# Gate projections of a hybrid decoder layer as plain fp32 matmuls inside the loop over cached blocks

## The chip, the cores and the metric

One core of a Trainium2 chip runs the whole layer. The metric is the device time of one execution in microseconds (us), the median of several runs. Engines are named as the profile names them: PE (TensorE, matmuls), PEld (its weight loads), DVE (VectorE), ACT (ScalarE), POOL (GpSimd), SP (SyncE, which here issues every DMA). PSUM has eight banks, which PE writes and DVE and ACT read.

## What is computed

One step of a one-layer decoder trunk for 512 prompt tokens and 8 samples of 8 new tokens, so T = 576 rows of D_MODEL = 1024. What matters of the reference:

```
xn   = rmsnorm(x) * ln1                          # (576, 1024)
proj = xn @ w_in                                 # q,k,v | RWKV columns | 2 x 1024 gate columns
a = moba(q, k, v, paged cache of 8 x 4096 rows)  # block-sparse attention, 8 heads of 64
b = rwkv7(RWKV columns, state)                   # time mixing, 8 heads of 64
merged = sigmoid(gate_a) * (a @ w_br_a) + sigmoid(gate_b) * (b @ w_br_b)
h = x + merged @ w_o
y = final_norm(h + convffn(rmsnorm(h)))
```

The two gates are 2 x 1024 output columns with K = 1024: 16 products of a 128-column weight tile (512 KB) with all 576 rows, each over 8 K slices of 128.

## The kernel before

Activations lie with features on the partitions and tokens along the free axis. The program is written out engine by engine; each engine runs its list in order and waits for semaphores. It has four stretches in time:

- **0 to 205 us**: norms of x, the projections for q, k, v and the RWKV columns, the preparation of the RWKV rows `rw` (20 rows of 576 columns: R, K, V, AL, BE, four head pairs each).
- **205 to 651 us**: the loop of STEPS = 68 steps over the cached blocks of the samples, four pairs of samples with 17 steps each (`PER`). At each step PE turns the probabilities (`turn_step`, L1052, T below), multiplies them with the cached values (`pv_step`, L1071, P), and multiplies queries with the next block's keys (`qk_step(i+1)`, L1038, Q). Between them lie the RWKV recurrence, 8 chunks of 64 tokens and one stage for the samples (157 stages, `chunk_stage`), and the prompt's attention (48 parts, `attention`). A planner, `layout`, gives each of these one of four places in a step, the even ones for chunk stages and the odd ones for either kind, by weights in units of work. The order in a step is T, part 0, part 1, P, Q, part 2, part 3. The chain through a step is Q, DVE row maximum (L1973), ACT exp (L1372), T, ACT copy of the turned block (L1399), P, ACT copy of the result (L1380).
- Each step reads one 2 MB block of keys and values from the cache by four DMAs (L588) into a ring of three slots (RING = 3). SP waits, before it issues the fill f, for the P that read the slot last. SP runs in order: whatever stands behind such a wait waits with it.
- **651 to 804 us**: the gate projections (`gate_part`), the branch projections (`branches`), and the merged sum; then w_o, the up-projection, convolution and down-projection until 1296 us.

Dense products are "split": x and w are each cut into a high part and a rest in the fp32r format, and `split_product` (L668) makes three products of the parts, each in two halves of 288 columns. So a K slice costs 6 matmuls, and each weight tile costs one ACT copy (L1278) and one POOL subtraction (L1574). For the gates, x is split anew on ACT and DVE in steps 61 to 64. `GATE_AT` puts the first gate product and the second into the last four steps; the other 14 follow the loop, two for each c of 0 to 7, then `branches(c)`. DVE multiplies a gate's sum by the row norm rs (`gate_out`, L2180), ACT takes the sigmoid (L1495), and DVE multiplies it with the branch (L2229). Of ACT's functions the loop uses exp above all; where a function of another set follows, an ACT_TABLE_LOAD stands in front of it (14 in the whole program).

The order at the end of the loop is:

```
for c in range(NG):
    if c + 1 < NG:
        gate_part(c + 1, 0, 0, KT)
        ...
            gate_part(c + 1, 1, 0, KT)
    branches(c)
```

Of the kernel before, what the change touches and what calls it, by code (L numbers as in the profile page):

```python
# [58 lines left out]
ARENA = 52944  # L59
# [3 lines left out]
W_OUT = W_GATE + 3 * NG  # L63
# [187 lines left out]
def fill_behind(i):  # L251
# [8 lines left out]
STATES_IN, STATES_OUT, X_IN, GATES_IN = (fill_behind(i + 1) for i in (LAST_UNIT, SAMPLE_END, SAMPLE_END + 1, LAST_CHUNK))  # L260


GATE_AT = {(STEPS - 4, 2): (0, 0, 3), (STEPS - 3, 0): (0, 3, 4), (STEPS - 3, 2): (0, 4, 7), (STEPS - 2, 0): (0, 7, 8), (STEPS - 2, 2): (1, 0, 3),
           (STEPS - 1, 0): (1, 3, 4), (STEPS - 1, 2): (1, 4, 8)}


def gate_products(c, s):

    if s < 2:
        return 4 * c - 1 + s if c else 1 + s  # L270
    return 4 * c + (8 - s if c + 1 < NG else 6 - s)


def gate_tile(c, s):

    return 3 * c + s
# [7 lines left out]
def build(nc, xin, kvcache, pages, s0t, sshift, sconv, pvec, consts, lora, w_in, w_br, w_o, w_up, w_down,  # L284
          yT, kT_out, v_out, vs_out, wkvp, tsh_out, conv_out, wkvs):
    ctx = ExitStack()
    with ctx:  # L287
# [70 lines left out]
        R, K, V, AL, BE = (rw[:, 4 * i:4 * i + 4, :] for i in range(5))  # L358
        wad = view(36608, T)
# [38 lines left out]
        rs = take(T)  # L398
        op = view(22016, OPS, P)
# [96 lines left out]

        def heads():
# [8 lines left out]
        w_a, w_g, w_u, w_d = sems("w_in", 4), sems("w_gate", 3), sems("w_up", 4), sems("w_down", 4)  # L506
# [23 lines left out]
        ga_mm, m_done, ga_sig, gn_rc = sem("gate_mm"), sem("m_done"), sem("gate_sigmoid"), sem("gn_inverse")  # L530
        ga_free = sems("gate_free", 4)
# [6 lines left out]
        N_STORES = 8  # L538
# [5 lines left out]
        def _(e):  # L544
# [69 lines left out]
            for c in range(1, NG):  # L614
                for s in range(2):
                    e.wait_ge(ga_mm, gate_products(c - 1, s))
                    e.dma_start(wrg[s], w_in[c + (26 + 8 * s)]).then_inc(w_g[s], 16)
                if c > 1:
                    e.wait_ge(ga_mm, gate_products(c - 2, 2))
                e.dma_start(wrg[2 + c % 2], w_br[c]).then_inc(w_a[3] if c % 2 else w_g[2], 16)  # L620

            for i in range(KT):
                if i < 4:
                    e.wait_ge(ga_mm, gate_products(*((NG - 1, 0), (NG - 1, 1), (NG - 2, 2), (NG - 1, 2))[i]))
                elif i >= 4:
                    e.wait_ge(o_mm, i - 3)
# [1752 lines left out]
```

## Time and profile before

| | us |
|---|---|
| median of 3 runs | 1295.76 |
| lowest and highest of the runs | 1293.63, 1299.85 |
| profiled execution, span from first to last instruction | 1295.7 |
| PE busy in the span | 1208.9 (93%) |
| DVE, POOL, ACT busy | 699.0, 421.5, 414.1 |
| span of the loop over cached blocks | 205 to 651 |
| end of the loop to the end of the last branch | 651 to 804 |

The profiled execution's span and the median of the runs agree within 0.1 us; no time outside the span is reported. PE is busy nearly all the time in the dense stretches, with the DMA engines a quarter used; in the loop PE has small gaps in each step and the DMA engines are nearly full. The share of busy time is the sum of these two kinds of stretch, so the views by stretch are the ones to read.

### The profile page before, as it was taken

The numbers are of one execution on the slowest core, as the hardware profiler recorded it, in microseconds if no ns is written. First come the engines' busy times: TensorE is split into PE (matmuls) and PEld (weight loads), VectorE is DVE, ScalarE is ACT, GpSimd is POOL, SyncE is SP. The second block draws the span as 40 slices with busy tenths as digits, with TensorE's granted clock in tenths as the row PEclk, the third lists the DMA queues.
The fourth block names the chain that finished last, engine by engine and source line by source line (L and its number), as shares of the span: only waits on it lengthen the run. The fifth ranks groups of instructions, "written<-read, shape, count | busy, mean of one in ns | idle before, by whom it ended". The sixth has DMA issues, their size and how long they took to land. (4 is left out here: it accounts for less than half of the span.)

```text
span 1295.7 us, 33349 instructions
## 1 busy us (share of the span) xinstructions
PE 1208.9 (93%) x14384; PEld 1100.2 (85%) x14384; DVE 699.0 (54%) x1076; ACT 414.1 (32%) x773; POOL 421.5 (33%) x299
## 2 busy tenths in 40 slices
PE   6999998998999899987789999999999999999996
PEld 6998996666766677645679999999999999999995
DVE  6457895344555554584562223248777877760002
ACT  5142331332333233322532221334343433342110
POOL 3334453011101110110133333635555555563440
PEclk9999997999999999999889999999999999999998
DMA  5232216988898789789722222222222222222211
GB/s 215 96 102 74 73 52 237 347 331 326 297 365 322 293 327 350 272 283 380 295 66 82 82 82 82 82 93 82 82 82 82 82 82 83 96 87 90 90 58 74
DMA packets 57254, 216.32 MB, mean 167 GB/s; under 512 B 6609, under 2 KB 6994, under 8 KB 56338
## 3 DMA queue, kind: packets, MB, share of 16 engines
q1 hardware_dynamic: 57106, 214.17, 46.4%
q8 instruction: 114, 1.87, 0.6%
q14 instruction: 34, 0.28, 0.1%
HBM read 207.78 MB, written 6.37 MB: 165 GB/s over the span
## 5 line engine op out<-in xcount | busy, mean ns | idle before, releaser
L668 PE MATMUL ps<-buffer_at 128*128 128x288 f32 (+2 forms) x5760 | 775.2, 297 | 5.9 <-POOL buffer_at L1574 5.9
L668 PEld LDWEIGHTS ps<-buffer_at 128*128 128x128 f32 x5760 | 769.7, 190 | 12.0 <-POOL buffer_at L1574 6.6
L1574 POOL TENSOR_TENSOR buffer_at<-buffer_at 128x1024 fp32r<-128x1024 f32 (+1 forms) x118 | 312.6, 2651 | 410.7 <-ACT buffer_at L1278 410.1
L1278 ACT ACTIVATE buffer_at<-buffer_at 128x1024 fp32r<-128x1024 f32 (+1 forms) x118 | 129.7, 1101 | 356.1 <-PE ps L668 197.8
L1626 POOL TENSOR_TENSOR buffer_at<-buffer_at 128x256 f32<-128x256 f32 x45 | 40.2, 923 | 330.3 <-DVE buffer_at L1873 330.3
L1071 PE MATMUL ps<-buffer_at 128*32 128x128 f32 x2048 | 73.0, 281 | 14.0 <-ACT buffer_at L1399 7.1
L1973 DVE TENSOR_REDUCE buffer_at<-ps 128x1 f32<-128x256 f32 (+1 forms) x68 | 28.0, 412 | 105.3 <-PE ps L1038 105.1
L1038 PE MATMUL ps<-buffer_at 128*32 128x256 f32 x1024 | 72.5, 395 | 8.0 <-DMA buffer_at<-in_kvcache 4.5
L2272 DVE SCALAR_TENSOR_TENSOR buffer_at<-buffer_at 128x592 f32<-128x592 f32 x44 | 70.9, 1611 | 15.3 <-ACT buffer_at L1548 15.3
L1071 PEld LDWEIGHTS ps<-buffer_at 128*32 128x32 f32 x2048 | 54.0, 112 | 23.6 <-issue 11.3
L2304 DVE TENSOR_TENSOR buffer_at<-buffer_at,ps 128x576 f32<-128x576 f32 x8 | 6.0, 755 | 112.6 <-PE ps L668 112.6
L1372 ACT ACTIVATE buffer_at<-ps,buffer_at 128x256 f32<-128x256 f32 (+1 forms) x68 | 31.6, 465 | 92.5 <-DVE buffer_at L1973 92.3
L2260 DVE TENSOR_TENSOR buffer_at<-ps,buffer_at 128x512 f32<-128x512 f32 x44 | 30.4, 691 | 47.6 <-PE ps L668 47.5
L1038 PEld LDWEIGHTS ps<-buffer_at 128*32 128x32 f32 x1024 | 34.1, 113 | 23.7 <-issue 14.4
L879 PEld LDWEIGHTS ps<-buffer_at 64*64 64x64 f32 x1152 | 39.2, 143 | 13.8 <-issue 9.7
L879 PE MATMUL ps<-buffer_at 64*64 64x64 f32 x1152 | 43.8, 230 | 4.9 <-DVEq L1863 2.6
L2283 DVE TENSOR_TENSOR buffer_at<-buffer_at 128x64 f32<-128x64 f32 x22 | 46.8, 2127 | 0.0
L1380 ACT ACTIVATE buffer_at<-ps 128x128 f32<-128x128 f32 x68 | 18.9, 277 | 80.2 <-PE ps L1071 75.2
L1888 DVE TENSOR_TENSOR buffer_at<-buffer_at,ps 128x512 f32<-128x512 f32 x42 | 28.8, 686 | 26.6 <-PE ps L898 26.4
L1548 ACT ACTIVATE buffer_at<-buffer_at 128x592 f32<-128x592 f32 x44 | 38.3, 869 | 11.0 <-DVE buffer_at L2262 11.0
L2180 DVE TENSOR_TENSOR buffer_at<-ps,buffer_at 128x576 f32<-128x576 f32 x16 | 12.1, 757 | 54.9 <-PE ps L668 54.8
L890 PEld LDWEIGHTS ps<-buffer_at 64*64 64x64 f32 x672 | 23.4, 136 | 20.6 <-issue 11.6
(254 smaller groups left out, 1320.1 us busy)
## 6 DMA issues: line engine op xcount, KB each, us to landing
buffer_at<-in_kvcache SPq DMA_DIRECT2D x256, 512.0 KB, 6.2
buffer_at<-in_w_up SPq DMA_DIRECT2D x44, 512.0 KB, 3.5
buffer_at<-in_w_in SPq DMA_DIRECT2D x42, 512.0 KB, 3.5
buffer_at<-in_w_down SPq DMA_DIRECT2D x16, 704.0 KB, 4.1
buffer_at<-in_w_br SPq DMA_DIRECT2D x8, 512.0 KB, 3.5
buffer_at<-in_w_o SPq DMA_DIRECT2D x8, 512.0 KB, 3.5
buffer_at<-in_xin SPq DMA_DIRECT2D x4, 576.0 KB, 7.1
buffer_at<-in_xin SPq DMA_DIRECT2D x1, 2304.0 KB, 10.6
```

Of the source, the lines that this page charges most:

```text
L668: ins = e.matmul(out, lhs, rhs[:, cols], start=(start and i == 0), stop=(stop and i == 2))
L879: i = e.matmul(ps[r, k % 3, j * 256 + hp * C:j * 256 + (hp + 1) * C], lhs[r, hp, :], right, start=True, stop=True)
L1038: m_ = e.matmul(ps[32 * hp:32 * hp + 32, 7, 0:BLK], qbd[:, (2 * p + s) * HP + hp, :], kvring[slot_of(f)][:, 2 * s:2 * s + 2, hp * PAGE:(hp ...
L1071: m_ = e.matmul(ps[32 * hp:32 * hp + 32, 6, 0:P], pT[i % 2][:, k, 32 * hp:32 * hp + 32], kvring[slot_of(f)][:, k, WA + hp * P:WA + (hp + 1 ...
L1278: e.activation(hi[:, :, :], raw, ACT.Copy).then_inc(w_hi, 1)
L1372: e.activation(pe_[i % 2][:, 0:w], ps[:, 7, 0:w], ACT.Exp, bias=low[p % 2][:, j:j + 1], scale=-1.0, accum_out=esum[p % 2][:, j:j + 1]).the ...
L1548: e.activation(cc[s], cu[s][:, 2:594], ACT.Identity, bias=pcol("cb", col), scale=pcol("cw2", col)).then_inc(up_c0, 1)
L1574: e.tensor_tensor(lo[:, :, :], raw, hi[:, :, :], ALU.subtract).then_inc(w_lo, 1)
L1626: i = e.tensor_tensor(amt[:, l, :, :], aa[:, 1, :, :], mone("lvl", 128 + 64 * l), ALU.mult)
L2260: e.tensor_tensor(cu[s][:, 2:514].rearrange("p (h n) -> p h n", h=2), ps[:, 2 * s:2 * s + 2, 0:256], rs[:, 0:512].rearrange("p (h n) -> p ...
L2272: ln.did(e.scalar_tensor_tensor(out=cc[s], in0=cu[s][:, 1:593], scalar=pcol("cw1", col), in1=cc[s], op0=ALU.mult, op1=ALU.add))
L2283: e.tensor_tensor(hh[:, j, SEQ:T].rearrange("p (b n) -> p b n", b=DB), cc[s][:, 512:592].rearrange("p (b n) -> p b n", b=DB)[:, :, 2:10], ...
```

## The change

The 16 gate projections become plain fp32 matmuls, not split, of one weight tile `gw` with an x that was scaled before: a "piece" is one K slice by one half of the tokens (256 or 320 columns), 16 pieces to a gate. 14 gates (224 pieces) go into steps 8 to 67 of the loop at places that `pieces()` chooses: each next piece goes to the step with the least load, at 7.2 units of work a piece, and there to the gap (T to P, or Q to T) with the smaller rest. That gives 168 pieces in steps 8 to 60 (0 to 5 a step) and 8 in each of steps 61 to 67, as 1, 2, 2, 3 over the four parts. The last 2 gates (32 pieces) stand behind the loop, and the branches follow.

All half gates of the loop use PSUM bank 6, so the first piece of a half waits for the sigmoid of the half before. The result of P moves from bank 6 to columns 256 to 383 of bank 5. ACT takes each half's sigmoid from PSUM into `gstage`, SP stores it to DRAM, and the tail reads it back (`gate_in`). The scaled x (`xg`) lies in columns of `rw` that the chunks need late: K, V, AL and BE of tokens 256 to 511 are spilled to DRAM (26 DMAs, 2 MB), x is read into their place, DVE scales it in steps 6 to 9 with 16 operations, and the spilled columns are read back (2 DMAs of 1 MB) before the chunks 4 and 6. The weight splits of the gates (ACT and POOL), the second split of x (ACT, DVE) and `gate_out` (DVE) fall away.

```diff
-GATE_AT = {(STEPS - 4, 2): (0, 0, 3), (STEPS - 3, 0): (0, 3, 4), ...
+def pieces():
+    load, rest, here = [], [], {}
+    for i in range(STEPS):
+        gap = [0, 0]
...
+        load.append(gap[0] + gap[1])
+        rest.append([gap[0] - 11, gap[1] - 23])
+    for _ in range(LOOP_GATES * PIECES):
+        i = min(range(FIRST_PIECE, STEPS), key=lambda n: (load[n], n))
+        load[i] += 7.2
+        g = int(rest[i][1] < rest[i][0])
+        rest[i][g] += 7.2
+        here[i, 2 * g + (here[i, 2 * g] >= here[i, 2 * g + 1])] += 1
+    return here
 # SP
+            def gate_w(t):
+                if t >= 2:
+                    e.wait_ge(half_mm, 2 * (t - 1))
+                e.dma_start(gw[t % 2], w_in[26 + t // 2 + 8 * (t % 2)]).then_inc(w_g[t % 2], 16)
+            def behind_fill(f):
+                if f == RING - 1:
+                    spill_keys(2)
+                    spill_keys(3)
+                elif f == RING:
+                    e.wait_ge(stored, 16 * STORED_EARLY)
+                    e.dma_start(xg[0], xin[:, :, 0:256]).then_inc(s_x[1], 16)
...
+                for q in range(2):
+                    if BACK_AT[q] == f:
+                        e.wait_ge(st_ready, 2 * q + 3)
+                        e.dma_start(rw[:, 4:20, 128 * q:128 * q + 128], spill[q]).then_inc(s_s0, 16)
+                for n in range(2 * LOOP_GATES):
+                    if STORE_AT[n] == f:
+                        e.wait_ge(half_sig, n + 1)
+                        e.dma_start(gates[n // 2][:, half_of(n)], gstage[:, half_of(n)]).then_inc(half_stored[n % 2], 16)
+                for t in range(GATES):
+                    if GATE_W_AT[t] == f:
+                        gate_w(t)
 # PE, turn_step (these waits leave pv_step)
+                    e.wait_ge(sa_oe, i)
+                if i > PER and i % PER == 12:
+                    e.wait_ge(sa_oo, i // PER + 1)
 # PE
-            def gate_part(c, s, k0, k1):
...
+            def gate_pieces(count):
+                for x_ in range(made[0], made[0] + count):
+                    n, k = x_ // KT, x_ % KT
+                    t, h = n // 2, n % 2
+                    if k == 0:
+                        if h == 0:
+                            e.wait_ge(w_g[t % 2], 16 * (t // 2 + 1))
+                        if n and n <= 2 * LOOP_GATES:
+                            e.wait_ge(half_sig, n)
...
+                    i_ = e.matmul(ps[:, half_bank(n), 0:(256, 320)[h]], gw[t % 2][:, k, :], xg[h][:, k, :], ...)
+            gate_pieces(3 * KT)
+            out_turn(PAIRS - 1)
+            gate_pieces(KT)
             for c in range(NG):
-                if c + 1 < NG:
-                    gate_part(c + 1, 0, 0, KT)
...
                 branches(c)
 # ACT
+            def half_sigmoid(n):
+                e.wait_ge(half_mm, n + 1)
+                if 2 <= n < 2 * LOOP_GATES:
+                    e.wait_ge(half_stored[n % 2], 16 * (n // 2))
+                d = gstage if n < 2 * LOOP_GATES else g7[n // 2 - LOOP_GATES]
+                e.activation(d[:, half_of(n)], ps[:, half_bank(n), 0:(256, 320)[n % 2]], ACT.Sigmoid).then_inc(half_sig, 1)
 # DVE
+                if FIRST_PIECE - 1 <= i < FIRST_PIECE + 3:
...
+                        e.scalar_tensor_tensor(out=xg[h][:, k, :], in0=xg[h][:, k, :], scalar=pcol("ln1", k), in1=rs[:, half_of(h)], ...)
```

On PE, in a light step of the loop (the 24th), this stood from one T to the next before:

```order
L1052 MATMUL ps<-buffer_at 128x128 x2
L896 MATMUL ps<-buffer_at 64x64 x8
L898 MATMUL ps<-buffer_at 64x64 x8
L832 MATMUL ps<-buffer_at 128x128 x2
L1071 MATMUL ps<-buffer_at 32x128 x16
L1038 MATMUL ps<-buffer_at 32x256 x8
L890 MATMUL ps<-buffer_at 64x64 x8
L1052 MATMUL ps<-buffer_at 128x128 x2
```

And now (T is L1195, P L1210, Q L1178, a piece L1317):

```order
L1195 MATMUL ps<-buffer_at 128x128 x2
L1036 MATMUL ps<-buffer_at 64x64 x8
L1038 MATMUL ps<-buffer_at 64x64 x8
L967 MATMUL ps<-buffer_at 128x128 x2
L1317 MATMUL ps<-buffer_at 128x256
L1210 MATMUL ps<-buffer_at 32x128 x16
L1178 MATMUL ps<-buffer_at 32x256 x8
L1030 MATMUL ps<-buffer_at 64x64 x8
L1317 MATMUL ps<-buffer_at 128x256 x4
L1195 MATMUL ps<-buffer_at 128x128 x2
```

One piece has come ahead of P and four ahead of the next T; nothing else moved.

On ACT, around steps 30 to 32, this stood before (exp is L1372, the copy of the turned block L1399, the copy of P's result L1380, copies for the prompt's attention and a chunk stage L1357 and L1409):

```order
L1357 ACTIVATE buffer_at<-ps 128x384 x2
L1380 ACTIVATE buffer_at<-ps 128x128
L1372 ACTIVATE buffer_at<-ps,buffer_at 128x256
L1399 ACTIVATE buffer_at<-ps 128x2x8x16
L1409 ACTIVATE buffer_at<-ps 128x256
L1380 ACTIVATE buffer_at<-ps 128x128
L1372 ACTIVATE buffer_at<-ps,buffer_at 128x256
```

And now (exp L1514, the two copies L1541 and L1522, the sigmoid L1609):

```order
L1499 ACTIVATE buffer_at<-ps 128x384 x2
L1522 ACTIVATE buffer_at<-ps 128x128
L1514 ACTIVATE buffer_at<-ps,buffer_at 128x256
L1609 ACT_TABLE_LOAD
L1609 ACTIVATE buffer_at<-ps 128x320
L1541 ACTIVATE buffer_at<-ps 128x2x8x16
L1551 ACTIVATE buffer_at<-ps 128x256
L1522 ACTIVATE buffer_at<-ps 128x128
L1514 ACT_TABLE_LOAD
L1514 ACTIVATE buffer_at<-ps,buffer_at 128x256
```

A table load and a sigmoid stand between an exp and the copy that P waits for, and a second load stands ahead of the next exp. The program has 67 ACT_TABLE_LOADs now.

On PE, at the end of the loop, this stood before (L1079 is the last `out_turn`):

```order
L668 MATMUL ps<-buffer_at 128x288 x18
L1052 MATMUL ps<-buffer_at 128x128 x2
L668 MATMUL ps<-buffer_at 128x288 x6
L1071 MATMUL ps<-buffer_at 32x128 x16
L668 MATMUL ps<-buffer_at 128x288 x102
L1079 MATMUL ps<-buffer_at 128x128
L668 MATMUL ps<-buffer_at 128x288 x1362
```

And now (the split products are L803):

```order
L1195 MATMUL ps<-buffer_at 128x128 x2
L1317 MATMUL ps<-buffer_at 128x320 x3
L1210 MATMUL ps<-buffer_at 32x128 x16
L1317 MATMUL ps<-buffer_at 128x320 x5
L1317 MATMUL ps<-buffer_at 128x256 x8
L1317 MATMUL ps<-buffer_at 128x320 x8
L1317 MATMUL ps<-buffer_at 128x256 x8
L1218 MATMUL ps<-buffer_at 128x128
L1317 MATMUL ps<-buffer_at 128x320 x8
L803 MATMUL ps<-buffer_at 128x288 x768
```

Behind the last P stand the last 5 pieces of the loop, 32 pieces, and then the branches and w_o alone (768 matmuls together).

On SP, behind the last block of the loop, four gate stores (L710) now stand ahead of the last two gate tiles (L684):

```order
L710 DMA gates<-buffer_at 128x256
L710 DMA gates<-buffer_at 128x320
L710 DMA gates<-buffer_at 128x256
L710 DMA gates<-buffer_at 128x320
L684 DMA buffer_at<-in_w_in 128x1024 x2
L690 DMA buffer_at<-in_w_br 128x1024 x4
```

The last of these stores waits for the sigmoid of the loop's last half.

## Rows read from the trace of the kernel before

**Rows 1.** By stretch: length; busy us (count) of PE, PEld, DVE, ACT, POOL; clock; DMA share; GB/s.

```profile
205.00:264.00 59.00, 50.61 (x1002) 37.67 (x1004) 27.53 (x60) 16.76 (x59) 10.46 (x12) 0.86 0.93 348
264.00:606.00 342.00, 306.65 (x6816) 228.13 (x6813) 187.30 (x429) 111.49 (x358) 33.29 (x38) 1.00 0.87 322
606.00:651.00 45.00, 34.36 (x520) 27.08 (x517) 25.90 (x46) 24.80 (x51) 4.90 (x3) 0.89 0.76 286
651.00:804.00 153.00, 147.36 (x1084) 146.89 (x1085) 52.32 (x89) 37.75 (x43) 59.46 (x25) 0.98 0.25 80
```

**Rows 2.** One light step in the timeline: start us, us, engine, line, tiles, [idle before <-releaser].

```profile
358.19 0.44 PE L1052 MATMUL ps<-buffer_at 128*128 128x128 f32 x2 [0.50 <-ACT buffer_at L1372]
...
360.06 1.08 PE L1071 MATMUL ps<-buffer_at 128*32 128x128 f32 x32
...
360.95 1.05 PE L1038 MATMUL ps<-buffer_at 128*32 128x256 f32 x16
...
361.93 0.68 PE L890 MATMUL ps<-buffer_at 64*64 64x64 f32 x16
...
362.07 0.42 DVE L1973 TENSOR_REDUCE buffer_at<-ps 128x1 f32<-128x256 f32 x1 [0.83 <-PE ps L1038]
...
362.53 0.47 ACT L1372 ACTIVATE buffer_at<-ps,buffer_at 128x256 f32<-128x256 f32 x1 [0.28 <-DVE buffer_at L1973]
...
363.15 0.44 PE L1052 MATMUL ps<-buffer_at 128*128 128x128 f32 x2 [0.53 <-ACT buffer_at L1372]
```

**Rows 3.** Timeline: a plain fp32 product of 288 columns, and two branches' ends in the tail.

```profile
861.24 2.10 PE L703 MATMUL ps<-buffer_at 128*128 128x288 f32 x8
...
810.24 0.76 DVE L2247 TENSOR_TENSOR buffer_at<-buffer_at,ps 128x576 f32<-128x576 f32 x1 [3.50 <-PE ps L668]
...
816.64 0.76 DVE L2247 TENSOR_TENSOR buffer_at<-buffer_at,ps 128x576 f32<-128x576 f32 x1 [5.64 <-PE ps L668]
```

**Rows 4.** Groups of the plain fp32 products: least, mean, most ns of one; forms.

```profile
L703 PE MATMUL ps<-buffer_at x16: 403/406/406, 23.1 to 862.9; 128*128 128x288 f32 x16
```

**Rows 5.** Timeline of PE at the end of the loop.

```profile
649.85 1.08 PE L1071 MATMUL ps<-buffer_at 128*32 128x128 f32 x32
650.86 3.45 PE L668 MATMUL ps<-buffer_at 128*128 128x288 f32 x24
655.77 6.66 PE L668 MATMUL ps<-buffer_at 128*128 128x288 f32 x48 [1.46 <-POOL buffer_at L1574]
666.61 6.68 PE L668 MATMUL ps<-buffer_at 128*128 128x288 f32 x30 [4.18 <-POOL buffer_at L1574]
```

**Rows 6.** Timeline around a table load in the loop.

```profile
549.52 0.28 ACT L1380 ACTIVATE buffer_at<-ps 128x128 f32<-128x128 f32 x1 [2.03 <-PE ps L1071]
...
549.81 1.28 ACT L1372 ACT_TABLE_LOAD   x1
...
550.32 0.42 DVE L1973 TENSOR_REDUCE buffer_at<-ps 128x1 f32<-128x256 f32 x1 [1.15 <-PE ps L1038]
...
551.11 0.47 ACT L1372 ACTIVATE buffer_at<-ps,buffer_at 128x256 f32<-128x256 f32 x1
```

**Rows 7.** A wait from 264 to 606: who <- for whom: us, times, longest.

```profile
PEld ps L1052 <- ACT buffer_at L1372: 13.1, 31, 1.1
```

**Rows 8.** DMA at its fullest in the loop, by stretch as in rows 1.

```profile
275.00:300.00 25.00, 22.60 (x504) 16.30 (x493) 8.44 (x21) 9.35 (x33) 0.00 (x0) 1.00 1.00 389
```

**Rows 9.** DMA issues: tiles, queue, count, KB each, us to landing.

```profile
buffer_at<-in_w_in SPq DMA_DIRECT2D x42, 512.0 KB, 3.5
```

**Rows 10.** Timelines: the last steps on PE and ACT, DVE's chain behind the loop.

```profile
622.88 1.94 PE L1071 MATMUL ps<-buffer_at 128*32 128x128 f32 x32 [2.30 <-DVE buffer_at L2043]
...
631.74 1.93 PE L1071 MATMUL ps<-buffer_at 128*32 128x128 f32 x32 [3.32 <-ACT buffer_at L1399]
...
649.43 0.37 ACT L1399 ACTIVATE buffer_at<-ps 128x256 f32<-128x256 f32 x1
...
664.39 2.31 DVE L2034 TENSOR_TENSOR buffer_at<-buffer_at 128x128 f32<-128x128 f32 x1
```

More of the change, by code:

```diff
@@ L259, with half_ends, fill_after @@
 LATE_AT = {(LAST_CHUNK + 1 + k // 2, 2 * (k % 2)): k for k in range(7)}
[L260 to L276, printed above, removed]
+STATES_IN, STATES_OUT, X_IN, BRANCHES_IN = (fill_behind(i + 1) for i in (LAST_UNIT, SAMPLE_END, SAMPLE_END + 1, LAST_CHUNK))
+GATES = 2 * NG
+LOOP_GATES = GATES - 2
+PIECES = 2 * KT
+FIRST_PIECE = 7
+def pieces():
+    load, rest, here = [], [], {}
+    for i in range(STEPS):
+        gap = [0, 0]
+        for part in range(4):
+            if (i, part) in CHUNK_AT:
+                gap[part // 2] += weight_of(CHUNK_AT[i, part])[0]
+            if (i, part) in UNIT_AT:
+                a = UNIT_AT[i, part]
+                gap[part // 2] += (3, 4, 2)[a % 3] * (a // 3 % 4 + 1)
+            here[i, part] = 0
+        load.append(gap[0] + gap[1])
[7 more added lines that the diff above has]
+    return here
+PIECES_AT = pieces()
+def half_ends():
+    at, n = [], 0
+    for i in range(STEPS):
+        for part in range(4):
+            n += PIECES_AT[i, part]
+            while len(at) < n // KT:
+                at.append((i, part))
+    return at
+HALF_ENDS = half_ends()
+def fill_after(i, part):
+    return next((f for f in range(RING, FILLS) if fill_step(f - RING) >= i + part // 2), FILLS)
+STORE_AT = [fill_after(*HALF_ENDS[n]) for n in range(2 * LOOP_GATES)]
+GATE_W_AT = [RING + 1, RING + 2] + [fill_after(*HALF_ENDS[2 * t - 3]) for t in range(2, GATES)]
+CHUNK_ENDS = {n: at for at, n in CHUNK_AT.items()}
+BACK_AT = [fill_after(*CHUNK_ENDS[(2 * q + 2) * CHUNK_STAGES - 1]) for q in range(2)]
+PREP_COUNT = (7, 14, 21, 27)
 def unit_of(u):
@@ L350, in build @@
         knr = view(43392, T)
-        dsq = view(34304, HP, T)
         wrg = [view(27392 + 1024 * i, KT, P) for i in range(4)]
+        wbr = [view(37760 + 1024 * i, KT, P) for i in range(4)]
         s0 = view(0, HP, DB, 64)
@@ L358, in build @@
         R, K, V, AL, BE = (rw[:, 4 * i:4 * i + 4, :] for i in range(5))
+        dsq_early = [rw[:, 4 + 4 * i:8 + 4 * i, 0:EARLY_T // 4] for i in range(HP)]
+        dsq_late = rw[:, 4:4 + HP, 0:LATE_T]
+        xg = (rw[:, 4:12, 256:SEQ], rw[:, 12:20, 256:T])
         wad = view(36608, T)
@@ L398, in build @@
         rs = take(T)
+        late_ab = take(2 * HP, NS)
+        gw = [take(KT, P) for _ in range(2)]
+        gstage = take(T)
+        g7 = [take(T), view(12544, T)]
         op = view(22016, OPS, P)
@@ L612, in _, with gate_in @@
                     e.dma_start(kT_out, kf[:, :, :]).then_inc(k_stored, 16)
-            for c in range(1, NG):
-                for s in range(2):
[L616 to L626, printed above, removed]
-                e.dma_start(wrg[i % 4], w_o[i]).then_inc(w_a[i % 4], 16)
+            behind_fill(FILLS)
+            def gate_in(c):
+                if c < 2:
+                    e.wait_ge(sa_pv, STEPS - 1)
+                else:
+                    e.wait_ge(m_done, c - 1)
+                for s in range(2):
+                    e.dma_start(gt[c % 2][s], gates[2 * c + s]).then_inc(gate_back[c % 2], 16)
+            for c in range(4):
+                branch_w(c)
+            for h in range(2):
+                e.wait_ge(half_stored[h], 16 * LOOP_GATES)
+            gate_in(0)
+            gate_in(1)
+            e.wait_ge(half_mm, 2 * GATES)
+            for i in range(4):
+                e.dma_start(wrg[i], w_o[i]).then_inc(w_d[i], 16)
+            for c in range(2, NG):
+                if c < NG - 1:
+                    gate_in(c)
+                if c + 2 < NG:
+                    branch_w(c + 2)
+            for i in range(4, KT):
+                e.wait_ge(o_mm, i - 3)
+                e.dma_start(wrg[i % 4], w_o[i]).then_inc(w_d[i % 4], 16)
             def up_tiles(it):
@@ L863, in gram @@
                 c = chunk_of(n)
-                sR, sK, sV, sA, sB = (a[:, :, cols_of(c)] for a in (R, K, V, AL, BE))
+                sR = R[:, :, cols_of(c)]
+                sK, sV, sA, sB = (keys_of(a, c) for a in (K, V, AL, BE))
+                if k == 0 and c in (4, 6):
+                    e.wait_ge(s_s0, 8 * (c - 2))
+                if k == 0 and c is None:
+                    e.wait_ge(qks_done, 3)
                 if k == 0 and n == 0:
@@ L1618, in _ @@
             decayed(HP - 1)
+            e.wait_ge(own["prep"], PREP_COUNT[HP - 1])
+            e.tensor_copy(late_ab, rw[:, 12:20, SEQ:T]).then_inc(qks_done, 1)
             def stage(n):
@@ L1631, in _ @@
                 stage(n)
[L1633 to L1638 removed]
+            for c in range(NG):
+                w_split(W_GATE + c, wbl[c % 4], wbr[c % 4], wbh[c % 2])
             for i in range(KT):
```

263 lines of the change are left out of this document (135 added, 128 removed).

## The prediction, made before the changed kernel ran

> **What bounds the kernel now.** I read the busy time by stretch first [rows 1]. PE is busy 306.65 of 342 us in the middle of the loop (264 to 606), 34.36 of 45 in the last steps and 147.36 of 153 behind the loop, so PE sets the time in all of them, tightest behind the loop. There the DMA engines are a quarter used and ACT and POOL have slack; in the loop DMA is at 0.87 of its share. Then the timeline of one light step [rows 2] shows where the loop's idle time of PE lies: T starts at 358.19 and again at 363.15, 4.96 us later, after 0.50 and 0.53 us of waiting for the exp on ACT. PE's queue is in order, so a gap is filled only by work that stands inside it. The rows of plain fp32 products [rows 3, 4] give the price of the new form, and two ends of branches in the tail that of the old one. The end of the loop [rows 5], a table load [rows 6], the waits for exp [rows 7], DMA at its fullest [rows 8] and a weight tile's landing [rows 9] price the rest.
>
> **The price of a gate.** The 8 instructions of 288 columns at 861.24 took 2.10 us, each 0.406 [rows 3, 4]; so they started (2.10 - 0.406)/7 = 0.242 us apart. They are 4 matmuls in the program, two instructions each: 0.484 us for a product of 288 columns. A piece has 256 or 320, so 288 on average. A gate is 16 of these, 7.74 us. Split, one weight tile costs 816.64 - 810.24 = 6.40 us in the tail [rows 3]. So each gate costs PE 1.34 us more than before; the change gains only by what it hides in gaps of the loop, and by the waits it removes behind it.
>
> **Behind the loop (-80).** Before, the last P ended at 650.86 [rows 5] and the last branch's sums begin at 810.24 - 6.40 = 803.84 with w_o: 153.0 us. Now 32 pieces, 32 x 0.484 = 15.5, and 8 branches at 6.40, 51.2. In front stands a new wait: the tile for gate 14 is issued behind the gate stores, the last of which waits for the sigmoid of the loop's last half. That sigmoid is about as long as an exp, 0.47 [rows 2], and a tile lands 3.5 us after its issue [rows 9]; with half a microsecond for hand-overs, 4.5. After such a pause PE runs slowly: behind the 4.18 us pause, 30 matmuls took 6.68 us, where 48 took 6.66 before [rows 5]; that is 6.68 - 30 x 0.139 = 2.5 over. I take 2. Sum 15.5 + 51.2 + 4.5 + 2 = 73.2, which is 79.8 less. The bounds are 66.7 (the tile is there in time) and 78. DVE's chain of the last samples ends at 664.39 + 2.31 = 666.7 [rows 10], 15.8 us behind the last P, and loses the two scalings inside it; `out_turn` stands about 20 behind it, so it doesn't become late. The splits of gate weights on ACT and POOL cost PE waits of 1.46 and 4.18 [rows 5], which are in the 153; the branch splits that stay have 6.4 us each and are hidden.
>
> **Steps 8 to 60 (+48).** 168 pieces are 81.3 us of PE work in a stretch with 342 - 306.65 = 35.4 us of idle PE [rows 1]. The order shows pieces in both gaps of a light step, one or two ahead of P and up to four ahead of T, so the work stands where the idle time is. I take 33 of it as used: 81.3 - 33 = 48. If all is used it is 46; if only the waits of T for exp are used, 13.1 us in 31 waits [rows 7], it is 68. I sit near the first, since the planner gives pieces by load, and the light steps are those that wait. Busy times of short matmuls hold some pipeline time, so more than 35.4 might be hidden; that is rival A.
>
> **DMA (0 in this stretch).** The loop now also moves 14 tiles (7 MB), 2.4 MB of x, 2 MB spilled and read back each, and 4.1 MB of gates: some 18 MB, 47 us at the 389 GB/s of its fullest stretch [rows 8]. About 11 MB of it fall in this stretch: 29 us on top of 0.87 x 342 = 298 us, 327 in a stretch that has become 390 long. It fits on the mean. SP's queue is in order: the reads of spilled columns wait for a chunk, the stores for a sigmoid, and the fills behind them wait too; the ring of three covers two steps.
>
> **Table loads (+4).** Each of 28 half sigmoids loads ACT's table and a later exp loads it back: 53 loads more, at 1.28 us [rows 6] 68 us on an ACT that is busy 111.49 of 342 us here [rows 1]. What shows on the path is less. Case one, a load ahead of exp: the load began at 549.81, DVE's maximum ended at 550.74, exp began at 551.11, 0.37 later against 0.04 in the light step [rows 2, 6]; so 0.33 is late, and PE had work. Case two, load and sigmoid ahead of the copy that P waits for: in the light step exp ends at 363.00. The load and a sigmoid of 0.45 end at 364.73 and the copy of 0.37 [rows 10] at 365.1. P stands 358.19 to 360.06, 1.87 us, behind T, and 0.48 more with its new piece: 363.15 + 2.35 = 365.5. So it just fits. I take +4 for all 28; the bounds are 0 and 28 x 2.57 = 72.
>
> The Trainium skill ("ScalarE: Activation LUTs", "What ACT_TABLE_LOAD costs") gives a switch of sets about 1283 ns of load and 1380 ns of drain, 2.66 us, and on the strength of that tells authors to batch activations by set. The trace agrees on the load (1.28) and shows no drain at this place: ACT's copy ahead of it ended at 549.80 [rows 6], the load began at 549.81 and exp 0.02 after it. By the page's figure the 53 loads would be 141 us on ACT, an estimate, in place of 68.
>
> **Before step 8 (+3).** 16 scalings on DVE of about the 0.42 us of a 256-column operation [rows 2], 7 us in steps 6 to 9, where DVE is busy 27.53 of 59 us [rows 1], and 4 MB of spills and x at a DMA share of 0.93: 0 to 8, I take 3.
>
> **Last seven steps (+7).** They took 45 us, 606 to 651 [rows 1]. Now a step is T 0.44, P 0.89, Q 0.98, from start to start [rows 2], and 8 pieces, 3.87: 6.2, and about 0.4 for the sigmoid that frees the one bank. Its DMA is 2.1 + 0.15 + 0.26 MB, 6.4 us at 389 GB/s [rows 8]. 7 x 6.6 = 46; the late norm's waits of 2.30 and 3.32 [rows 10] keep about 3, and the stores that SP waits for, ahead of fills, 3 more: 52. Bounds 42 and 57. Losing the split of x on ACT and DVE there gives nothing by itself.
>
> **Sum.** -80 + 48 + 4 + 3 + 7 = -18. The profile's span is 1295.7 and the runs' median 1295.76, so the forecast stands for both: 1277.
>
> **Rivals.**
>
> *A, the gaps take more.* Matmuls of 64 rows are counted busy beyond the time in which they hold PE, so pieces go in between at less than 0.484, and the last steps stay at 45. For it: P is listed with 1.08 us and Q starts 0.89 us after it [rows 2], so busy times overlap what follows, and the true idle time is above 35.4. Against it: T waits only 13.1 us for exp in all [rows 7]. The loop costs +41 in place of +62: 1257.
>
> *B, the other side: ACT's table switches get onto the chain.* Place: between exp and the copy for P, and between P's copy and the next exp. In light steps the first has only 0.4 us to spare by the sum above, and a half ends in a light step by design. The price decides from (1302.2 - 1273)/28 = 1.0 us per half; at 1.6, when one load is bare and the other a quarter, it is 1318, fully bare 1345. Against it: 0.33 us was late at the one load that I could follow [rows 6]. By the page's 2.66 a fully bare pair would cost 5.3 per half and the run 1273 + 149 = 1422, an estimate that the missing drain speaks against.
>
> *C, the gaps take less.* Only the waits for exp are filled (+68), the last steps cost their upper end (+12) and the tail and the rest are as above: -80 + 68 + 12 + 3 = +3 from which the table loads' 0 to 4 hardly move it: 1298. For it: pieces are one block of up to 4, 1.9 us, ahead of T, and where idle time lies between chunk stages they don't reach it.
>
> **How the numbers follow.** The forecast has 0.48, A 0.19, C 0.18, B 0.15. This kernel's runs can tell 0.5% from no change, so the bounds are 1289.3 and 1302.2. Faster is the forecast and A, 0.67; same is C, 0.18; slower is B, 0.15. The forecast's own terms reach from about 1262 to 1290. The range for 8 in 10 leaves out B's upper part and the far end of A: 1249 to 1306.
>
> **What would show it.** (1) In the changed profile the last P should end about 62 us later than now, near 713, and w_o should begin about 73 us behind it or its last pieces. (2) The stretch from step 8 to 60 should be about 390 us with PE idle under 10. (3) A pause of 4 to 5 us of PE on the tile behind the loop. (4) 67 table loads, with P waiting for ACT's copy about as seldom as now. (5) DMA share at or under 0.9. Wrong would be: P or T waiting for ACT with totals of tens of us (B), PE waiting for cached blocks because SP's queue stands at a store or a spilled column, or PE idle time in the loop still near 35 (C).

## The result and the profile after

The changed kernel is slower: 1311.32 us median of four runs (1310.77 to 1311.69) against 1295.41 of the kernel before, a ratio of 1.0113 (95% interval 1.0093 to 1.0134). The forecast was 1277 with 1249 to 1306. The profiled execution of after has a span of 1308.9 us and a time of 1311.01; the span of before was 1295.7, so the traces are compared by spans, 13.2 us apart. (Times lie 1.7 to 2.2 us above spans in all runs but one, so that the span and the median of the kernel before agreed within 0.1 us was chance. That I took span and time for the same shifts no term.)

By the stretches of the prediction, cut at the starts of the exps of steps 0, 8 and 61, at the end of the last P, and at the start of the sums with w_o:

| | before | after | forecast of the difference | measured |
|---|---|---|---|---|
| up to exp 0 | 210.5 | 213.5 | } +3 | +3.0 |
| steps 0 to 8 | 53.1 | 61.9 | } | +8.8 |
| steps 8 to 60, with the table loads | 342.7 | 406.4 | +52 | +63.7 |
| step 61 to the end of the last P | 44.5 | 55.9 | +7 | +11.4 |
| behind the last P, up to w_o | 153.0 | 79.5 | -80 | -73.5 |
| from w_o | 491.9 | 491.8 | 0 | -0.1 |

The start of exp 0 lies between 210.5 and 214.3 in all kernels below, and at 210.5 in e2_apart, which shares that code with after, so the 3.0 there is taken as scatter. Every other term is worse than forecast, by 31 us in all. The stretches of after, in the columns of [rows 1]:

```profile
205.00:275.40 70.40, 54.41 (x1007) 40.54 (x1005) 30.12 (x66) 16.45 (x59) 10.68 (x12) 0.85 0.93 350
275.40:681.80 406.40, 385.87 (x7171) 284.96 (x7173) 193.70 (x439) 170.49 (x418) 33.76 (x39) 1.00 0.82 296
681.80:737.68 55.88, 49.01 (x542) 34.36 (x537) 19.84 (x44) 34.86 (x59) 0.00 (x0) 0.97 0.66 228
737.68:817.15 79.47, 72.27 (x466) 67.00 (x463) 48.54 (x65) 16.55 (x20) 29.40 (x11) 0.96 0.42 147
```

In the second row PE has 385.87 us of work, 78.5 more than the 307.37 of the same steps before; 81.3 were forecast. But PE's idle time is 20.5 us, where some 2 were forecast. DMA is less used than before. So neither the price of the pieces nor DMA is what went wrong there. PE's waits over the whole execution of after say who holds it (whom PE waited for, us in all, times, longest):

```profile
PE ps L1317 <- ACT buffer_at L1609: 18.7, 15, 2.9
...
PE ps L1178 <- DMA buffer_at<-in_kvcache: 9.2, 3, 4.3
PE ps L1317 <- DMA buffer_at<-in_w_in: 5.7, 1, 5.7
...
PE ps L1195 <- ACT buffer_at L1514: 1.1, 2, 0.5
PE ps L1210 <- ACT buffer_at L1541: 0.9, 1, 0.9
```

T doesn't wait for exp any more in steps 8 to 60: the 1.1 us lie ahead of step 8, where the kernel before has the same 1.1. (Behind step 8 it had 7.2 us of such waits on PE; the 13.1 of [rows 7] are those of its weight loads.) P waits 0.9 us for ACT's copy. So the chain that rival B watched is clear of the table loads. What waits is a piece (L1317) for a sigmoid (L1609): 18.7 us in 15 places, 12.0 of it in steps 8 to 60 and 6.7 in the last seven. The timeline of after at one of these places:

```profile
387.07 0.47 ACT L1514 ACTIVATE buffer_at<-ps,buffer_at 128x256 f32<-128x256 f32 x1 [1.05 <-DVE buffer_at L2118]
387.08 0.30 PEld L1317 LDWEIGHTS ps<-buffer_at 128*128 128x128 f32 x2
387.08 0.81 PE L1317 MATMUL ps<-buffer_at 128*128 128x320 f32 x2
...
387.53 0.37 ACT L1551 ACTIVATE buffer_at<-ps 128x256 f32<-128x256 f32 x1
...
387.92 1.28 ACT L1609 ACT_TABLE_LOAD   x1
...
389.22 0.44 ACT L1609 ACTIVATE buffer_at<-ps 128x320 f32<-128x320 f32 x1
...
389.80 1.53 PE L1317 MATMUL ps<-buffer_at 128*128 128x256 f32 x6 [1.91 <-ACT buffer_at L1609]
```

A half gate ends with the piece that ends at 387.89. The next piece stands right behind it and wants the same PSUM bank, so it waits for the sigmoid that empties the bank. ACT runs in order: exp, a chunk's copy, then the table load at 387.92, and the sigmoid only at 389.22. PE stood 1.91 us, with T queued behind the waiting piece. Without the load, 1.28, it would have been about 0.6, an estimate that e1_copy tests.

The table of pieces in the program says where this must happen. Of the 21 halves that end in steps 8 to 60, 10 are followed by the next half within the same gap, each time ahead of T; and the 10 waits of the trace there lie in just these gaps. In the last seven steps every half ends ahead of T and the next begins behind it.

The program's table loads in after, by line (count | busy us, mean ns), with those of the sigmoids, of the loop's exp and of the prompt's exp:

```profile
L1609 ACT ACT_TABLE_LOAD x28 | 35.9, 1283 | 0.6
...
L1514 ACT ACT_TABLE_LOAD x20 | 25.7, 1283 | 0.4
...
L1489 ACT ACT_TABLE_LOAD x6 | 7.7, 1283 | 0.1
```

### The profile page after: what moved, and what is told of

Its sections match the earlier page's. It is cut to its first block and busy times, and to the rows that moved or that the text cites. A ratio compares the mean times of both kernels' runs of the same rounds, so it can differ in the third digit from the quotient of the medians.

```text
span 1308.9 us, 32896 instructions
## 1 busy us (share of the span) xinstructions
PE 1231.8 (94%) x14128; PEld 1087.7 (83%) x14128; DVE 688.5 (53%) x1068; ACT 461.7 (35%) x818; POOL 388.4 (30%) x284
## 5 line engine op out<-in xcount | busy, mean ns | idle before, releaser
L803 PE MATMUL ps<-buffer_at 128*128 128x288 f32 (+2 forms) x4992 | 670.3, 297 | 1.8 <-DVE buffer_at L2366 1.5
L803 PEld LDWEIGHTS ps<-buffer_at 128*128 128x128 f32 x4992 | 666.3, 190 | 6.3 <-issue 5.3
L1718 POOL TENSOR_TENSOR buffer_at<-buffer_at 128x1024 fp32r<-128x1024 f32 (+1 forms) x102 | 278.7, 2735 | 387.3 <-ACT buffer_at L1420 386.7
L1420 ACT ACTIVATE buffer_at<-buffer_at 128x1024 fp32r<-128x1024 f32 (+1 forms) x102 | 112.6, 1108 | 334.9 <-PE ps L803 240.5
L1317 PE MATMUL ps<-buffer_at 128*128 128x320 f32 (+1 forms) x512 | 155.4, 433 | 24.4 <-ACT buffer_at L1609 18.7
L1317 PEld LDWEIGHTS ps<-buffer_at 128*128 128x128 f32 x512 | 90.7, 194 | 57.7 <-issue 19.4
L1178 PE MATMUL ps<-buffer_at 128*32 128x256 f32 x1024 | 69.4, 389 | 9.3 <-DMA buffer_at<-in_kvcache 9.2
L1210 PE MATMUL ps<-buffer_at 128*32 128x128 f32 x2048 | 69.5, 276 | 2.4 <-issue 1.5
L1210 PEld LDWEIGHTS ps<-buffer_at 128*32 128x32 f32 x2048 | 52.0, 109 | 18.2 <-issue 14.7
L1514 ACT ACTIVATE buffer_at<-ps,buffer_at 128x256 f32<-128x256 f32 (+1 forms) x68 | 31.7, 466 | 71.5 <-DVE buffer_at L2118 71.2
L1522 ACT ACTIVATE buffer_at<-ps 128x128 f32<-128x128 f32 x68 | 18.9, 278 | 91.4 <-PE ps L1210 87.9
L1178 PEld LDWEIGHTS ps<-buffer_at 128*32 128x32 f32 x1024 | 32.2, 111 | 22.5 <-issue 12.1
L1541 ACT ACTIVATE buffer_at<-ps 128x256 f32<-128x256 f32 x64 | 24.4, 382 | 73.6 <-PE ps L1195 73.6
L1019 PEld LDWEIGHTS ps<-buffer_at 64*64 64x64 f32 x1152 | 38.9, 143 | 12.2 <-issue 8.2
```

Of the source, the lines that this page charges most:

```text
L803: ins = e.matmul(out, lhs, rhs[:, cols], start=(start and i == 0), stop=(stop and i == 2))
L1019: i = e.matmul(ps[r, k % 3, j * 256 + hp * C:j * 256 + (hp + 1) * C], lhs[r, hp, :], right, start=True, stop=True)
L1178: m_ = e.matmul(ps[32 * hp:32 * hp + 32, 7, 0:BLK], qbd[:, (2 * p + s) * HP + hp, :], kvring[slot_of(f)][:, 2 * s:2 * s + 2, hp * PAGE:(hp ...
L1210: m_ = e.matmul(pvo[32 * hp:32 * hp + 32, :], pT[i % 2][:, k, 32 * hp:32 * hp + 32], kvring[slot_of(f)][:, k, WA + hp * P:WA + (hp + 1) * ...
L1317: i_ = e.matmul(ps[:, half_bank(n), 0:(256, 320)[h]], gw[t % 2][:, k, :], xg[h][:, k, :], start=(k == 0), stop=(k == KT - 1))
L1420: e.activation(hi[:, :, :], raw, ACT.Copy).then_inc(w_hi, 1)
```

## Experiments

**Theory M**: the loss in the loop is PE standing at the one PSUM bank for a sigmoid with a table load in front of it. **Rival L**: any evacuation by ACT is late there, load or not. **Rival D**: DMA and SP's queue hold the loop, and PE's waits are only where it shows. Four kernels tell these apart, and settle the wait behind the loop.

**e1_copy.** The loop's gates leave PSUM by a copy, which needs no other table; the sigmoid follows in the tail, on the gates read back.

```diff
-                e.activation(d[...], ps[...], ACT.Sigmoid).then_inc(half_sig, 1)
+                e.activation(d[...], ps[...], ACT.Copy if n < 2 * LOOP_GATES else ACT.Sigmoid).then_inc(half_sig, 1)
...
             for c in range(2, NG):
+                tail_sigmoid(c - 2)
                 branch_split(c)
+            tail_sigmoid(NG - 2)
```

> ACT copies each half gate of the loop out of PSUM instead of taking its sigmoid there; the sigmoid follows behind the loop, on the gates read back from DRAM (two ACTIVATEs of 576 columns for each of seven c). So no table loads in the loop (67 fall to about 14), and the rest is as in the changed kernel. Theory M (the loss in the loop is PE waiting at the one PSUM bank for a sigmoid that has a table load of 1.28 us in front of it): the waits of PE for ACT at a half's first piece, 18.7 us in 15 places with the last two steps, fall to about 0.5 us each, 8 us; the run loses 10 to 13 us, to 1299 or so. Rival L (any evacuation by the in-order ACT is late, load or not): waits stay over 15 us, the run changes by less than 4. Rival D (the loop is held by DMA and SP's queue, PE's waits are only where it shows): waits move to the cached blocks, the run stays at 1311.

Measured: 1295.1 us (ratio to before 0.9998, 0.998 to 1.0015), 16 less than the changed kernel. Steps 8 to 60 took 398.4 us in place of 406.4. PE's wait in e1_copy, with the same place in the timeline as above:

```profile
PE ps L1318 <- ACT buffer_at L1610: 6.5, 12, 1.1
```

```profile
382.48 0.81 PE L1318 MATMUL ps<-buffer_at 128*128 128x320 f32 x2
...
383.32 0.44 ACT L1610 ACTIVATE buffer_at<-ps 128x320 f32<-128x320 f32 x1 [0.35 <-PE ps L1318]
...
383.90 1.53 PE L1318 MATMUL ps<-buffer_at 128*128 128x256 f32 x6 [0.62 <-ACT buffer_at L1610]
```

The same piece now waits 0.62 us and not 1.91: the difference, 1.29, is the table load. 12.2 of the 18.7 us are gone, 7.3 in steps 8 to 60 and 4.9 behind them, as theory M had it. L asked for over 15 us of waits and D for 1311 us, so both are out, though a third of the wait stays with a copy too.

Part of what is left of the 16 us is a second price of the longest wait, here in after and then in e1_copy:

```profile
729.09 2.39 ACT L1601 ACTIVATE buffer_at<-buffer_at 128x576 fp32r<-128x576 f32 x4
...
731.49 1.28 ACT L1609 ACT_TABLE_LOAD   x1
...
733.22 3.52 PE L1317 MATMUL ps<-buffer_at 128*128 128x320 f32 x6 [2.88 <-ACT buffer_at L1609]
```

```profile
719.94 1.88 PE L1318 MATMUL ps<-buffer_at 128*128 128x320 f32 x6 [1.13 <-ACT buffer_at L1610]
```

The half had ended at 730.11, but four casts of ACT stood ahead of the load. Behind the 2.88 us PE's granted clock was 0.52 (733.22 to 736.70), near the lower of its two levels (1.2 of 2.4 GHz), and the same six matmuls took 3.52 us and not 1.88.

**e2_apart.** The sigmoids stay; no half begins in the gap in which the one before ended.

```diff
+def apart(here):
+    out, made, late = {}, 0, 0
+    for i in range(STEPS):
+        for g in range(2):
+            late += here[i, 2 * g] + here[i, 2 * g + 1]
+            take = late if (i, g) == (STEPS - 1, 1) else min(late, KT - made % KT)
+            out[i, 2 * g] = take // 2
+            out[i, 2 * g + 1] = take - take // 2
+            made, late = made + take, late - take
+    return out
+PIECES_AT = apart(PIECES_AT)
```

> The sigmoid stays in the loop; only the table of pieces changes: no half begins in the gap (T to P, or Q to T) in which the one before ended, so a T or a P and Q lies between them, and the pieces that are due there come in the next gap. Same pieces, same sums. Theory M: most of the 18.7 us of waits at the bank go, since T, or P and Q, and chunk work cover 1.3 to 1.8 us; PE's idle time in steps 8 to 60 falls from 20.5 to about 10, the run by 10 to 15 us, to 1298. Rival L expects the same here. Rival D: no change, 1311.

Measured: 1300.85 us (1.004, 1.0023 to 1.0057), 10.5 less than the changed kernel, at the low end of what was expected. PE's idle time in steps 8 to 60 fell to 11.3 us (about 10 expected).

PE's wait in e2_apart, in steps 8 to 60 and then in the last seven:

```profile
PE ps L1333 <- ACT buffer_at L1625: 1.8, 3, 0.9
```

```profile
PE ps L1333 <- ACT buffer_at L1625: 7.4, 5, 2.9
```

In steps 8 to 60 the wait went, 12.0 to 1.8. In the last seven it stayed, 6.7 to 7.4: there every half ended ahead of T in the changed kernel already, and T is 0.4 us.

**e3_apart_copy.** Both edits.

> Both edits: copies instead of sigmoids in the loop, and halves that begin in another gap than the one in which the last ended. Theory M: nothing of the wait is left but in the last seven steps with a tenth or two each; the run falls by 17 to 20 us, to 1292. If the table loads cost more than at the bank (exp, or the copy that P waits for, late), it falls further, to under 1288.

Measured: 1291.25 us (0.9975, 0.9962 to 0.9988), 20 less than the changed kernel and below the kernel before. The wait, and the stretch from step 8 to 60:

```profile
PE ps L1334 <- ACT buffer_at L1626: 2.4, 5, 1.1
```

```profile
276.40:670.30 393.90, 385.01 (x7153) 283.46 (x7151) 194.26 (x439) 119.13 (x379) 33.92 (x39) 1.00 0.84 306
```

PE is idle 8.9 us there and the steps took 51.2 us more than before. No table load of a gate is left in this loop, so the forecast to compare with is +48, without the +4: it was 3 us too good for the loop without this wait.

**e6_sp_order.** SP issues gate tile 14 ahead of the four last stores.

```diff
+                for t in range(GATES - 1):
+                    if GATE_W_AT[t] == f == FILLS:
+                        gate_w(t)
                 for n in range(2 * LOOP_GATES):
                     if STORE_AT[n] == f:
...
                 for t in range(GATES):
-                    if GATE_W_AT[t] == f:
+                    if GATE_W_AT[t] == f and (f < FILLS or t == GATES - 1):
                         gate_w(t)
```

> Only SP's order behind the loop: the tile of gate 14 is issued ahead of the last four gate stores, not behind them. Theory: PE's wait of 5.69 us for that tile goes, and what stays is the sigmoid of the loop's last half, 0.6 us; the low clock of the first pieces behind it goes too (1 to 2 us). The run falls by 5 to 7, to 1305. Rival: the chain of the last samples (DVE, then out_turn) or the branch tiles come late instead, and it falls by less than 3.

Measured: 1304.87 us (1.0082, 1.0051 to 1.0112), 6.4 less. PE behind the loop, in the timelines of after and then of e6_sp_order:

```profile
737.68 2.96 PE L1317 MATMUL ps<-buffer_at 128*128 128x320 f32 x10
746.33 13.38 PE L1317 MATMUL ps<-buffer_at 128*128 128x256 f32 x48 [5.69 <-DMA buffer_at<-in_w_in]
```

```profile
736.31 2.96 PE L1320 MATMUL ps<-buffer_at 128*128 128x320 f32 x10
739.84 11.45 PE L1320 MATMUL ps<-buffer_at 128*128 128x256 f32 x48 [0.57 <-issue]
```

The wait of 5.69 is 0.57, and the 24 pieces (48 instructions) behind it take 11.45 us in place of 13.38. The granted clock behind the pause was 0.50 in after (746.33 to 749.30) and 1.00 in e6_sp_order, and that cost 1.9 us. The forecast had 4.5 and 2 for the two. The rival, under 3, is out.

**Steps 0 to 8.** Theory E: the bytes added there make PE wait for cached blocks, 9.2 us in after where the same steps of before had 2.1. Rival F: a wait in SP's queue or DVE's scalings hold them. Rival G: the bytes cost the same wherever they are. Two kernels leave bytes out; one moves them.

**e4_no_spill.** No spill and no way back; **e10_no_spill_no_x** leaves out the reads of x as well.

```diff
-                    e.dma_start(spill[q][:, a - 4:b - 4, :], rw[:, a:b, 256 + 128 * q:384 + 128 * q]).then_inc(stored, 16)
...
-                        e.dma_start(rw[:, 4:20, 128 * q:128 * q + 128], spill[q]).then_inc(s_s0, 16)
```

```diff
-                    e.dma_start(xg[0], xin[:, :, 0:256]).then_inc(s_x[1], 16)
-                    e.dma_start(xg[1], xin[:, :, 256:T]).then_inc(s_x[2], 16)
```

> Leaves out the spill of K, V, AL and BE of tokens 256 to 511 and its way back (28 DMAs, 4 MB); the chunks 4 to 7 compute with what lies there, so their values are wrong, and all instructions of the engines stay. x, the gate tiles, pieces, sigmoids and stores are as in the changed kernel. What is tested: steps 0 to 8 of the loop take 61.9 us in the changed kernel and 53.2 before. Theory E (the bytes added there, with a DMA share of 0.93 already before, make PE wait for cached blocks): without the spill about 1.8 of some 4 MB fall away there, and steps 0 to 8 lose 4 to 6 us; the run 1306. Rival F (a wait in SP's queue, for x or the stores, holds the fills, not the bytes): less than 2 us.

> Leaves out the spill and its way back and the reads of x for the gates as well; pieces multiply what lies in those columns, so the gates and the chunks 4 to 7 are wrong. Tiles, scalings, pieces, sigmoids and stores stay. Steps 0 to 8 took 61.9 us in the changed kernel, 56.9 without the spill, 53.2 before. Theory E (bytes): 53 to 55 now. Rival F (the scalings of DVE or SP's order cost it): 56 to 57, as without the spill. The run, 1302 to 1306.

Steps 0 to 8 took 56.9 and 52.6 us (61.9 in after, 53.1 before). PE's waits for cached blocks up to there (9.2 us in after) in before, e4_no_spill and e10_no_spill_no_x:

```profile
PE ps L1038 <- DMA buffer_at<-in_kvcache: 2.1, 1, 2.1
```

```profile
PE ps L1171 <- DMA buffer_at<-in_kvcache: 6.8, 3, 3.4
```

```profile
PE ps L1169 <- DMA buffer_at<-in_kvcache: 2.9, 2, 2.7
```

Theory E holds for these steps: the wait goes with the bytes, in two parts, while DVE's scalings, which rival F named, stay in both kernels. (The waits make up 7.1 of the 8.8 us; PE's busy time is 1.6 more, and its granted clock was at about half behind the waits of 3.9 and 4.3 us.) Of the whole times, e10_no_spill_no_x gave 1301.1 (1.0048, 1.003 to 1.0066), 10 less than the changed kernel. e4_no_spill gave 1309.45 with single runs from 1302.05 to 1313.22, so what the spill alone is worth in the whole stays open within 9 us.

**e8_later_x.** The last spills, the reads of x and the first gate tiles come six blocks later, and `FIRST_PIECE` is 13.

```diff
-FIRST_PIECE = 7
+FIRST_PIECE = 13
...
-                if f == RING - 1:
+                if f == RING + 4:
...
-                elif f == RING:
+                elif f == RING + 6:
```

> Only the places in SP's order change: the last spills, the reads of x and the first two gate tiles come six blocks later, and the first piece six steps later (step 13; the pieces of steps 8 to 12 go to later steps by the same rule). Theory E: the added bytes meet a loop with more room for them; steps 0 to 8 come back to 54 to 56 us, later steps take 1 to 3 us more, the run falls by 4 to 7, to 1306. Rival G (the bytes cost the same wherever they are): no change.

Measured: 1310.2 us (1.0107, 1.0082 to 1.0133), no change, where theory E expected 1306. Steps 0 to 8 fell to 48.6 us, but steps 8 to 60 rose to 418.5, from 406.4: 13.3 less and 12.1 more. Rival G holds: behind step 8 PE now waits for cached blocks as long as it did ahead of it in after.

```profile
PE ps L1178 <- DMA buffer_at<-in_kvcache: 8.2, 3, 5.3
```

The other 4 of the 12.1 are again the clock. PE behind the longest of these waits (286.64 to 291.89), in the columns of [rows 1]:

```profile
291.89:297.40 5.51, 5.51 (x66) 3.84 (x67) 2.61 (x8) 0.95 (x3) 0.00 (x0) 0.50 1.04 413
```

PE was busy all of 5.51 us at a granted clock of 0.50, the lower level, which is about 2.8 us lost, an estimate. Behind a wait of 2.18 us at the bank six matmuls of 320 columns took 3.36 us (325.64), 1.5 more than the 1.88 above. In after the granted clock is 1.00 from step 8 to 60. So the count of pieces, 168 in both kernels, is not needed to explain it.

**e5_one_of_eight.** What the pieces' PE work costs net.

```diff
+                    if n < 2 * LOOP_GATES and k < KT - 1:
+                        continue
                     i_ = e.matmul(ps[:, half_bank(n), ...
```

> Of the 8 K slices of each half gate in the loop only the last is multiplied; seven eighths of the gate products of 14 gates are left out. Waits, sigmoids, table loads, stores, tiles and spills stay. What is tested: what the PE work of the pieces itself costs net in the loop. By the sum with idle time, steps 8 to 60 (406 us with pieces, 343 before) should fall by 50 to 58, since 73 us of PE work go and 15 to 20 of idle time come back, to about 352, and the last seven steps by 3; the run 1255. If instead DMA, SP's queue or the table loads hold the loop, it falls by under 30, to 1281 or above.

Measured: 1264.26 us (0.9754, 0.9727 to 0.9781); steps 8 to 60 took 366.4 us, 40.0 less than in after, where 50 to 58 were expected. 147 pieces at 0.484 are 71 us of PE work, so 31 of it was hidden in after. The expectation missed because 25.7 us of idle time came back (20.5 to 46.2), not 15 to 20. The waits at the bank stay, now in front of T, which is next in PE's queue (e5_one_of_eight, two of its waits):

```profile
PE ps L1195 <- ACT buffer_at L1612: 11.2, 7, 1.9
...
PE ps L1192 <- ACT buffer_at L1612: 2.8, 2, 1.7
```

These 14.0 us and 10 us for the pieces that are left come to about the 23.7 us by which steps 8 to 60 are still longer than before; that it is these two alone is not shown.

**e7_no_delay and e9_all**, the edits together: copy, halves apart, SP's order; in e9_all the later x too.

> As e9_all, with x at its place in the changed kernel (first piece in step 8): copies in the loop, halves apart, the tile of gate 14 ahead of the stores. From e3_apart_copy (1291) less the 6 of e6_sp_order: 1285. If the later x is worth nothing in all (rival G), this is equal to e9_all, 1283, within 3; if it is worth 4 to 7, this is 1287 to 1290.

> Copies in the loop with sigmoids behind it, halves apart, the tile of gate 14 ahead of the stores, and x six steps later, together. If the losses found so far are separate terms: 1311 - 20 - 6 - 5 = 1280, below the kernel before by 15. If they share a cause, 1285 to 1290.

Measured: e7_no_delay 1283.89 us (0.9908, 0.9886 to 0.993), e9_all 1283.32 (0.9902, 0.9877 to 0.9928). Both beat the kernel before by some 12 us. The terms add up nearly, 1311 - 20 - 6 = 1285, and the later x is again worth nothing; e9_all had been expected at 1280 with it.

## Why the prediction was wrong, step by step

- **The price of a gate: right.** Forecast 0.484 us for 288 columns. The 24 pieces behind the loop in e6_sp_order, two thirds of 256 columns and one of 320, took 11.45 us: 0.477 for 277 columns on average, against 0.466 by the forecast's price.
- **What the gaps hide: right.** 33 of 81 us were taken as hidden in steps 8 to 60; e5_one_of_eight shows 31 of 71, and e3_apart_copy, without the new wait and without table loads, came to +51.2 where the term was +48. That is 30 of 81, 3 less than forecast. Rivals A (+41 for the loop) and C (+68) are both out: neither were the gaps deeper, nor did the pieces miss them.
- **Table loads, +4: the step that failed.** The two cases weighed, a load ahead of exp and a load ahead of the copy for P, were not underpriced: those waits came to nothing behind step 8 and to 0.9 us. The third, the first piece of the next half, was named only for the last seven steps, at 0.4 us each for "the sigmoid that frees the one bank", without its table load. It cost 12.0 us in steps 8 to 60, which with the +51.2 of e3_apart_copy gives 63.2 of the 63.7 measured, and 6.7 in the last seven where 2.8 were set down. The order showed it: in the fence on PE four pieces stand in one group ahead of T, so where a half ends inside a group the next begins there, and the fence on ACT shows the load ahead of the sigmoid. Reading the two together for one boundary gives 1.28 + 0.44 and hand-overs, less what ACT had already spent on the load; the program's table gives 10 such boundaries. The signs that the prediction listed for being wrong had P or T waiting for ACT, and no piece.
- **Rival B: right in sign and in the engine, wrong in place.** Slower by ACT's table switches had 0.15. B asked for 1.0 us per half on the chain of exp and P; what came was 18.7 us over 28 halves, 0.67, at the bank, and the early bytes and the tail supplied the rest. B's price would alone have left the run at 1273 + 19 = 1292.
- **Last seven steps, +7: mis-sized by 4.4.** The waits at the bank were 6.7 us and not 2.8, since loads and ACT's casts stood ahead of the sigmoids, and the half clock behind the longest of them cost 1.6 more. Five pieces, 3 us, that the forecast counted here lie behind the last P, so some 2 us of this stretch stay open.
- **Before step 8, +3: mis-sized.** The bounds were 0 to 8; steps 0 to 8 took 8.8 more. The stretch had a DMA share of 0.93 already [rows 1], and x, two tiles and twelve spills are some 4 MB, 12 us at the 348 GB/s of that row; taking less than the upper bound was no reading of it. e4_no_spill and e10_no_spill_no_x show that the bytes are the cause.
- **Behind the loop, -80: 6.5 too good.** The wait for the tile was 5.69 and not 4.5; the last five pieces, 2.96 us, were put into the last step and lie behind the last P; and the eight branches took 53.4 us and not 51.2, of which 1.51 are PE waiting for DVE (810.42). DVE came late because its cast and its subtraction there took 2.55 and 2.83 us beside four subtractions of POOL; another cast, with POOL idle, took 0.46:

```profile
803.68 11.05 POOL L1718 TENSOR_TENSOR buffer_at<-buffer_at 128x1024 fp32r<-128x1024 f32 x4 [3.67 <-ACT buffer_at L1420]
804.20 2.55 DVE L2372 CAST buffer_at<-buffer_at 128x576 fp32r<-128x576 f32 x1
806.78 2.83 DVE L2374 TENSOR_TENSOR buffer_at<-buffer_at 128x576 fp32r<-128x576 f32 x1
...
809.53 1.41 DVE L2366 TENSOR_TENSOR buffer_at<-buffer_at,ps 128x576 f32<-128x576 f32 x2
...
810.42 19.82 PE L803 MATMUL ps<-buffer_at 128*128 128x288 f32 x147 [1.51 <-DVE buffer_at L2366]
...
818.73 0.46 DVE L2372 CAST buffer_at<-buffer_at 128x576 fp32r<-128x576 f32 x1
```

- **DMA in the loop, 0: right for the time as it came.** Its share fell from 0.87 to 0.82 as the stretch grew.

The Trainium skill ("ScalarE: Activation LUTs", "Table sets: the hidden batching unit") asks for activations to be batched by set. The runs agree in the outcome: e1_copy does just that and gained 16 us. The Trainium skill ("ScalarE: Activation LUTs", "What ACT_TABLE_LOAD costs") gives about 1283 ns for a load and 1380 ns of drain. The rows agree on the load, 1283, and show no drain: the load at 387.92 began 0.02 us behind the copy ahead of it, and the sigmoid at 389.22 0.02 us behind the load.

## What to carry over

When work is put into gaps of an in-order engine, follow its result as well as its work: who empties the buffer, what stands in front of that on the other engine (a table load counts), and how soon the first engine wants the buffer again. A single buffer between two engines cost the whole round trip here at each hand-over that fell inside one gap; ending a batch at the end of a gap, or emptying by an operation without a table of its own, took most of it back. A new transfer in a stretch whose DMA share is 0.93 is priced near its full length (8.8 us came of the 12 that these bytes take), and one that is merely moved later is not yet hidden. And a pause of PE can be paid twice: behind the pauses of 2.9, 5.3 and 5.7 us shown here the granted clock was at half, which cost 1.6 to 2.8 us more each.

## What was not expected of the hardware

A table load begins as soon as ACT has finished what stands ahead of it, and doesn't wait for the data of the function behind it. In [rows 6] the load began at 549.81, and the maximum that its exp needs ended at 550.74; in after a load ran from 601.95 to 603.24, and its sigmoid waited for PE until 606.02. So an idle ACT hides a load. A busy ACT adds its own work to it: at 731.49 the load began behind four casts, 1.4 us after the half had ended.

DVE's cast to fp32r took 2.53 to 2.55 us in after in the seven places where POOL's subtraction was running, and 0.46 in the eighth and in all eight of the kernel before. Six of the seven ended about 0.3 us behind the POOL operation beside them, as if held by it; the profile doesn't show why.
